# A gate's second product placed inside the first chunk of a chunked recurrence

### What does this kernel compute?

```python
def rwkv7_time_mix(h, mix, w_r, w_k, w_v, w_o, w0, w1, w2, a0, a1, a2, g1, g2, ...):
    ...
    r = xr @ w_r
    k = xk @ w_k
    v = xv @ w_v
    ...
    g = jax.nn.sigmoid(xg @ g1) @ g2          # g2 is 160 x 1024: the gate's second product
    ...
    y = wkv7_scan(rh, decay, kh, vh, -kk, kk * ah)
    ...
    return ((yn + bonus) * g) @ w_o           # the gate is used behind the recurrence
```

### What does the change do?

TensorE issues the eight tiles of the gate's second product inside chunk 0: tile 0 behind `first(0)`, 1 ahead of `doubled(0, 0)`, 2 ahead of `doubled(0, 2)`, 3 ahead of level 3, 4 and 5 ahead of `doubled(0, 3)`, 6 ahead of level 4, 7 behind it. ScalarE's copies out of PSUM move with them. The preparation of the two or three weight chunks beyond the gate's (`ahead`) goes behind chunk 0's last level on both engines. On VectorE the second operation of `first(c + 1)` goes from level 1 to level 2's end, and the eight `decayed` pairs, four in level 2 and four in level 3 before, come as two, three and three, one link later each.

```diff
 TensorE
-            for k in range(KT):
+            def gate(k):
                 b = opened()
                 if k == 0:
                     pe.wait_ge(s_gpl, 2)
...
             first(0)
+            gate(0)
...
+                if c == 0:
+                    gate(1)
                 doubled(c, 0)
...
+                if c == 0:
+                    gate(2)
                 doubled(c, 2)
                 if new:
                     tokens("tb", c + 1, aT)
...
+                if c == 0:
+                    gate(3)
                 off_diagonal(c, 3)
...
+                if c == 0:
+                    gate(4)
+                    gate(5)
                 doubled(c, 3)
...
+                if c == 0:
+                    gate(6)
                 off_diagonal(c, 4)
+                if c == 0:
+                    gate(7)
                 if new:
                     first(c + 1)
 ScalarE
-            for k in range(KT):
-                ahead(("gb", k))
+            upper(last_chunk["gb", KT - 1])
+
+            def gate(k):
                 act.wait_ge(s_mm, done["gb", k])
                 took(("gb", k), act.activation(gT[:, k, :], psum_of("gb", k)[:, 0:T2], ACT.Copy))
...
                 doubled(c, 4)
+                if c == 0:
+                    ahead(("gb", KT - 1))
 VectorE
-            ahead(("gb", KT - 1))
+            lower(last_chunk["gb", KT - 1])
...
                 dve.wait_ge(s_mm, done[name, c])
+                if name == "br" and c == 2:
+                    dve.wait_ge(s_mm, done["gb", KT - 1])
...
             def first(c):
...
-                dve.wait_ge(s_vec, own.n)
-                dve.tensor_tensor(d, d, every(id2[:, 0:n]), ALU.add).then_inc(s_e, 1)
+                entered[c] = own.n
+
+            def with_identity(c):
+                d = EE[:, :, 0:WS[c]]
+                dve.wait_ge(s_vec, entered[c])
+                dve.tensor_tensor(d, d, every(id2[:, 0:WS[c]]), ALU.add).then_inc(s_e, 1)
...
             first(0)
+            with_identity(0)
...
-                if c == 0:
-                    for k in range(4):
-                        decayed(k, 1, s_fd)
                 doubled(c, 2)
+                if new:
+                    with_identity(c + 1)
                 off_diagonal(c, 3)
...
                 if c == 0:
-                    for k in range(4, KT):
+                    for k in range(2):
                         decayed(k, 1, s_fd)
                 doubled(c, 3)
+                if c == 0:
+                    for k in range(2, 5):
+                        decayed(k, 1, s_fd)
                 off_diagonal(c, 4)
+                if c == 0:
+                    for k in range(5, KT):
+                        decayed(k, 1, s_fd)
+                    ahead(("gb", KT - 1))
```

More of the change, by code:

```diff
@@ L2389, in gram @@
                                                           kept, ALU.mult))
+            entered = {}
             def first(c):
```

### Where does the old version spend its time?

One profiled execution on the slowest core, in us unless ns is written; L12 is line 12 of the kernel. 1 busy time (PEld: TensorE's weight loads), 2 busy tenths in 40 slices (PEclk: granted clock), 3 DMA queues, 4 the chain that ended last, 5 costly groups with the idle time before them and its releaser, 6 DMA issues.

```text
span 1646.1 us, 35624 instructions
## 1 busy us (share of the span) xinstructions
PE 1524.5 (93%) x14631; PEld 1450.3 (88%) x14631; DVE 1101.5 (67%) x1628; ACT 830.1 (50%) x1436; POOL 325.7 (20%) x349
## 2 busy tenths in 40 slices
PE   7778999999999968987987999999999997799998
PEld 7775999999999957876767999999999995599998
DVE  6966677757766486975566766556665578577753
ACT  5567644555444348743444444454444444664542
POOL 0604211122111142443201111111111141021100
PEclk9989999999999989999997999999999998899999
DMA  7540455564555533330003555545555531155553
GB/s 249 175 148 1 142 192 182 186 197 154 180 171 184 172 103 112 120 103 4 4 4 102 170 177 169 191 154 182 174 171 181 174 129 64 37 182 188 183 184 124
DMA packets 67697, 235.33 MB, mean 143 GB/s; under 512 B 8272, under 2 KB 11472, under 8 KB 67536
## 3 DMA queue, kind: packets, MB, share of 16 engines
q1 hardware_dynamic: 66096, 231.31, 42.9%
q10 hardware_dynamic: 1440, 1.76, 0.4%
HBM read 230.94 MB, written 1.05 MB: 141 GB/s over the span
## 4 chain that ended last, share of the span: by engine, by line
PE 78%; DVE 12%; issue 5%; ACT 2%; POOL 1%; DMA 0%; DVEq 0%; POOLq 0%; ACTq 0%
PE ps L499 77%; DVE w_lo L1909 2%; PE ps L507 1%; DVE cacc L2035 1%; DVE rs L2439 1%; DVE xraw L2283 1%; PE ps L896 1%; POOL sq L2839 0%; DVE scr L2642 0%; DVE ZZ L2407 0%; ACT w_hi L1288 0%; POOL sR L2829 0%; DVE hn L2271 0%; DVE sR L2138 0%; DVE sR L2143 0%
## 5 line engine op out<-in xcount | busy, mean ns | idle before, releaser
L1909 DVE TENSOR_TENSOR w_lo<-w_raw,w_hi 128x1024 fp32r<-128x1024 f32 x434 | 603.0, 1393 | 79.2 <-ACT w_hi L1288 79.1
L1288 ACT ACTIVATE w_hi<-w_raw 128x1024 fp32r<-128x1024 f32 x434 | 455.9, 1052 | 191.5 <-PE ps L499 181.6
L499 PE MATMUL ps<-x_hi,w_hi 128*128 128x272 f32 (+1 forms) x1800 | 520.8, 289 | 11.9 <-DVE w_lo L1909 11.8
L499 PE MATMUL ps<-x_hi,w_lo 128*128 128x272 f32 (+1 forms) x1800 | 517.2, 287 | 0.0
L499 PE MATMUL ps<-x_lo,w_hi 128*128 128x272 f32 (+1 forms) x1800 | 516.1, 287 | 0.0
L499 PEld LDWEIGHTS ps<-x_hi,w_hi 128*128 128x128 f32 x1800 | 342.0, 190 | 16.8 <-DVE w_lo L1909 12.4
L499 PEld LDWEIGHTS ps<-x_hi,w_lo 128*128 128x128 f32 x1800 | 342.1, 190 | 0.0
L499 PEld LDWEIGHTS ps<-x_lo,w_hi 128*128 128x128 f32 x1800 | 341.6, 190 | 0.3
L499 PE MATMUL ps<-f_prod_hi,w_lo 128*128 128x272 f32 (+1 forms) x880 | 251.0, 285 | 0.0
L499 PE MATMUL ps<-f_prod_hi,w_hi 128*128 128x272 f32 (+1 forms) x880 | 250.7, 285 | 0.0
L499 PE MATMUL ps<-f_prod_lo,w_hi 128*128 128x272 f32 (+1 forms) x880 | 250.2, 284 | 0.0
(11 more groups left out here) (390 smaller groups left out, 2239.8 us busy)
## 6 DMA issues: line engine op xcount, KB each, us to landing
w_raw<-w_dram SPq DMA_DIRECT2D x434, 512.0 KB, 3.4
h<-x_dram SPq DMA_DIRECT2D x4, 256.0 KB, 5.9
out_dram<-h SPq DMA_DIRECT2D x1, 1024.0 KB, 4.7
cs<-consts_dram SPq DMA_DIRECT2D x1, 704.0 KB, 7.6
cs<-consts_dram ACTq DMA_DIRECT2D x1, 552.5 KB, 3.3
cs<-consts_dram SPq DMA_DIRECT2D x1, 436.0 KB, 9.5
cs<-consts_dram SPq DMA_DIRECT2D x1, 400.0 KB, 3.1
Xc<-kcT ACTq DMA_DIRECT2D x2, 128.0 KB, 5.1
```

The lines of the kernel that those rows point to most:

```text
L499: return pe.matmul(o, lhsT, rhs, start=start, stop=stop)
L1288: act.activation(hi_at(n), raw_at(n), ACT.Copy).then_inc(s_hi, 1)
L1909: dve.tensor_tensor(lo_at(n), raw_at(n), hi_at(n).bitcast(F32), ALU.subtract).then_inc(s_lo, 1)
```

### How long did it take before?

| what | us |
|---|---|
| median of 3 runs | 1650.17 (1645.46 to 1652.73) |
| profiled execution, its own time | 1648.09 |
| its span in the trace | 1646.1 |
| TensorE busy | 1524.5 (93%) |
| VectorE busy | 1101.5 (67%) |
| ScalarE busy | 830.1 (50%) |
| 725 to 732 (the gate's block): TensorE busy | 7.00 of 7.00 |
| 738 to 760 (chunk 0's levels): TensorE busy, VectorE busy | 14.91 and 13.86 of 22.00 |
| 760 to 785 (chunk 1's levels): TensorE busy, VectorE busy | 20.92 and 11.77 of 25.00 |

### Did it help?

Change in run time: -0.43%.

| what | before | after |
|---|---|---|
| median of 12 runs, us | 1648.32 (1645.46 to 1653.04) | 1641.76 (1640.30 to 1645.48) |
| ratio to before, 95% interval | | 0.9957 (0.9945 to 0.9970) |
| span of the profiled execution, us | 1646.1 | 1640.7 |
| bonus sum to the first product behind the recurrence, us | 154.18 | 146.22 |

The kernel became 0.43% faster, 6.6 us by the medians and 7.1 by the ratio. The last row of the table is the start of the first `ps<-yp_hi,w_hi` less the start of `ps<-kr,cs` in each trace: the stretch that the change touches became 7.96 us shorter.

The account below looks back on a forecast made before the run. TensorE is first full (gate's block), then chunk 0 is bound by the chain from TensorE over VectorE or ScalarE and back. Gains of 6.6 and 2.75, chunk 1 about even, sum to 9.3 us, less 0.7: 1641.5 us, between 1637 and 1646.5.

Parts of the forecast that it names:

- a gain of over 0.5%: Whole kernel: faster by over 0.5% had a chance of 0.53, within 0.5% 0.44, slower by over 0.5% 0.03.
- 6.6 us from bringing the Gram product forward: Ahead of the recurrence: its first Gram product gains the block's 6.15 us and some 0.5 of 0.65 us idle.
- 2.75 us in chunk 0, 1.5 of it from the clock: Chunk 0: gains 0.7, 0.7, 1.1 and 1.5 from the clock, losses 0.5 and 0.75, in all 2.75 us.
- Tile by tile, each pays by the hole that it meets: Chunk 0: tiles 0 and 1 cost nothing; 2, 3 and 6 gain 0.7, 0.7, 1.1; 4 and 5 lose 0.5, 7 loses 0.75.
- VectorE's order opens the hole of level 2: Chunk 0, level 2: the identity's 1.43 us addition goes, with nearly all the 1.5 us hole; 0.7 gained after tile 2.
- Chunk 1 gains 0.9 us in level 2 and loses as much to the weight halves at its entry: Chunk 1: about 0.9 us gained in its level 2, about as much lost to weight halves at its entry.
- Filled holes should keep the clock up: Chunk 0's end, behind 1.88 us of idle: the slow stretch runs at a higher clock, 1.5 us gained.
- The slower side: Tiles delay each link, 6.15 us return, halves hold up chunk 1, low clock costs 3 us: 1653; over 0.5% slower, chance 0.03.
- allowance of 0.7 for links that meet each other less well: Whole sum: 0.7 us taken off the 9.3 us gain because links may meet each other less well.

### Why the prediction came out right, and where it missed

The forecast was 1641.5 us, the measured median 1641.76. The main cause is the one that it named: 6.15 us of gate products stood as a block in front of the recurrence while TensorE idled for 7.9 us inside chunk 0, and the change put them into that idle time. The Gram product came 6.87 us earlier, chunk 0 idled for 0.24 us instead of 7.9, and chunk 0 still became 2.14 us shorter (28.40 to 26.26 us). The size was not met as well as the time: the forecast took 8.6 us off, and the medians moved by 6.6. The forecast gave its greatest chance, 0.53, to a gain of over 0.5%; measured is 0.43% (0.30% to 0.55%).

- 6.6 us from bringing the Gram product forward: 6.87 us in both traces of the changed kernel. Right; the idle 0.65 us ahead of the block went whole, and not 0.5 of it.
- 2.75 us in chunk 0, 1.5 of it from the clock: 2.14 us. Hole by hole, from start to start of TensorE's products, it is this:

| stretch of chunk 0 | before, us | after, us | gain | forecast |
|---|---|---|---|---|
| first Gram product to level 1's `ZZ` product, tiles 0 and 1 | 12.30 | 12.29 | 0.01 | 0 |
| to level 2's `ZZ` product, tile 2 and VectorE's new order | 5.01 | 4.43 | 0.58 | 0.7 |
| to level 3's transposes, tile 3 | 3.13 | 2.44 | 0.69 | 0.7 |
| to level 3's `ZZ` product, tiles 4 and 5 | 2.19 | 2.79 | -0.60 | -0.5 |
| to level 4's transposes, tile 6 | 2.51 | 1.42 | 1.09 | 1.1 |
| to the last product, tile 7 and the clock | 3.26 | 2.89 | 0.37 | -0.75 + 1.5 |

The starts of the second to the fifth row, before:

```profile
742.85 0.63 PE L499 MATMUL ps<-ZZ,DT 55*55 55x55 f32 x32 [0.24 <-DVE ZZ L2407]
...
747.86 0.63 PE L499 MATMUL ps<-ZZ,DT 55*55 55x55 f32 x32 [1.47 <-DVE ZZ L2407]
...
750.99 0.63 PE L896 MATMUL ps<-cs,DL 128*128 128x128 f32 x4 [1.48 <-DVE DL L2413]
...
753.18 0.63 PE L499 MATMUL ps<-ZZ,DT 55*55 55x55 f32 x32 [1.01 <-DVE ZZ L2407]
```

and after:

```profile
736.15 0.63 PE L499 MATMUL ps<-ZZ,DT 55*55 55x55 f32 x32 [0.24 <-DVE ZZ L2449]
...
740.58 0.63 PE L499 MATMUL ps<-ZZ,DT 55*55 55x55 f32 x32
...
743.02 0.60 PE L898 MATMUL ps<-cs,DL 128*128 128x128 f32 x4
...
745.81 0.63 PE L499 MATMUL ps<-ZZ,DT 55*55 55x55 f32 x32
```

The tiles are the term that was mis-sized: 0.77 us each in the block, but 0.85 to 0.95 from a tile's start to the start of what follows it once they stand between other products, and 1.08 for one (729.32 to 730.17, 748.32 to 749.27, 731.28 to 732.36), 7.25 us for the eight. Tile 7 took 0.95 and the clock gave 1.3 us, and not 0.75 and 1.5.

- Tile by tile, each pays by the hole that it meets, and VectorE's order opens the hole of level 2: the table bears it out, and running the two parts apart shows what each does. With the tiles moved and VectorE's order left as it was, chunk 0 took 28.15 us and the kernel 0.27% less than before (0.14% to 0.40%): the tiles added nothing to the chunk, as they filled its waits and the half-speed stretch at its end, 1.3 us, was gone. With the order alone chunk 0 took 24.62 us and the kernel 0.18% less (0.05% to 0.32%). Together they give 26.26: with VectorE's order changed the waits are too narrow for eight tiles, which then cost 1.64 us, but the sum is still the better one. Wherever the tiles stood in chunk 0, the weight halves had moved too, two roundings on ScalarE and two subtractions on VectorE for later weights, to behind chunk 0's last level or further; moved alone, with all else as before, they gained nothing that shows (1647.5 us, ratio 0.9981 to 1.0011).
- Chunk 1 gains 0.9 us in level 2 and loses as much to the weight halves at its entry: this is the step that failed. The gain was 0.70 us (13.11 to 12.41 from the second ZZ product to the chunk's end). The halves lengthened the wait at chunk 1's first ZZ from 1.01 to 2.05 us, which is the 0.9 and a bit; but behind it TensorE ran at a granted clock of 0.76 over 7 us, two groups took 1.74 and 1.96 us where they take 1.04 and 1.09, and that cost another 1.57 us. With the halves moved on into chunk 1's levels both went, 2.62 and 2.61 us in two traces, and the kernel took 1638.8 and 1639.5 us. So the change as it is gives back 2.6 us, and the prediction had put that at 0.9.
- Filled holes should keep the clock up: only in chunk 0. The kernel before ran at half speed for some 3.4 us at chunk 0's end, the changed one for as long behind chunk 1's entry, so the 1.3 us gained in the one are more than lost in the other, 1.57. The first row is before, the second after:

```profile
755.50:758.90 3.40, 3.21 (x67) 2.91 (x69) 0.72 (x3) 0.60 (x1) 1.07 (x1) 0.50 0.00 0
755.40:758.70 3.30, 3.30 (x48) 2.67 (x40) 0.39 (x1) 0.35 (x1) 0.00 (x0) 0.50 0.43 153
```

- The slower side, that tiles delay every link and the 6.15 us come back: it didn't happen; a variant of it, tiles that cost 1.64 us, did only in a chunk that had just been made 3.78 us shorter.

From the bonus sum, the last product ahead of the gate's block, to the product behind the recurrence the changed kernel is 7.96 us shorter in the first trace: 6.87 + 2.14 - 1.05 - 1.57 + 0.70 from what is told above, + 1.60 in chunk 3, - 0.75 in chunk 2 and chunk 4, + 0.02 behind. The 1.60 us in chunk 3 are not the change's: in a second trace of the same kernel they were absent (29.00 us, as before). Chunk 2 swings as well: it took 23.99 us in the first trace, with two pauses of TensorE of 0.40 and 0.87 us for which the profile shows no cause, 22.63 in the second without them, and 23.51 before with the one of 0.87.

So up to chunk 1's end the change gave 7.1 us, where the forecast had 9.35 before its allowance of 0.7 for links that meet each other less well. The 2.3 us between are 0.6 in chunk 0 and 1.9 in chunk 1 less 0.3 at the Gram product; the allowance covers a third of them, and its reason isn't the one that came. That the time came within 0.3 us all the same is luck: the forecast was counted down from 1650.17 us, the median of 3 runs, and over 12 runs the kernel before takes 1648.32, 1.85 us less. Counted from there it would have been 1639.7.

The span fell by 5.4 us and the touched stretch by 7.96, because of the clock's swings elsewhere: between 1360 and 1430 us, in attention code that the change leaves alone, the changed kernel's first trace loses 2.1 us of its lead at a granted clock of 0.80 against 0.83 (its second trace loses 4.5 us there). The medians' 6.6 lie between.

What stays open: why the half-speed stretch follows the wait at chunk 1's entry in the whole change (both traces) and doesn't with the same wait of 2.05 us and VectorE's old order, or with 2.14 us and the tiles in one block in front. So the wait alone doesn't bring it. It was absent in all four traces in which the wait was 1.0 us.

Here are the two cases side by side in the stretches' rows, first the changed kernel's second trace, in which the block of full work ends at 750:

```profile
728.00:750.00 22.00, 21.71 (x592) 18.69 (x591) 14.93 (x37) 11.16 (x23) 7.97 (x7) 1.00 0.01 4
750.00:757.00 7.00, 4.95 (x114) 4.04 (x108) 2.86 (x6) 2.62 (x6) 0.00 (x0) 0.76 0.45 152
```

and then the kernel with the tiles moved and VectorE's old order, whose clock stays at 1.00 through the same wait; both second rows begin 2.26 us ahead of the first ZZ product:

```profile
730.67:752.67 22.00, 20.33 (x552) 17.33 (x552) 14.79 (x35) 10.24 (x21) 6.45 (x6) 1.00 0.05 11
752.67:759.67 7.00, 4.69 (x172) 3.90 (x166) 3.85 (x9) 3.11 (x6) 0.00 (x0) 1.00 0.38 126
```

The kernel that kept its clock was the less busy one in both stretches, so these rows don't explain it.

The columns are those of the busy times by stretch: length, busy time and instructions of TensorE, its weight loads, VectorE, ScalarE and GpSimd, granted clock, DMA share and rate. 0.76 over 7 us is the mean of a part at the lower level, half of full speed (1.2 GHz), and the rest at the upper (2.4 GHz). The Trainium skill, "TensorE: Matmul & The Clock Gate", Part 1, says that one kernel has a different number of matmuls at the lower clock at its start from run to run. The 29.00 against 27.49 us of chunk 3 in two traces of one kernel are a swing of that kind in the middle of a kernel: the longer one holds a stretch at a granted clock of 0.50, from 801 to 804 us, the shorter one none.

### What carries over to other kernels?

A block of independent products in front of a latency-bound chain is worth as much as the chain has idle time on that engine: list the waits link by link, lay the pieces into them, and count each piece at its price between other work (here 0.91 us on average, not the 0.77 of the block). Look at where the side work of the other engines lands as well, here two roundings of about 1 us and two subtractions of 1.2 us that had been free in the block and cost 2.6 us at the entry of the next chunk, 1.05 as a longer wait and the rest by a half-speed stretch that doesn't follow such a wait in every kernel; work like this goes into the chain's own slack, one piece at a time. Whatever is left of a wait can cost more than its length, if TensorE comes out of it at half speed, so the clock column is read for the stretch behind the wait too. And a forecast of a few us is counted from a median that is known better than that: 3 runs and 12 runs of the same kernel differed here by 1.85 us.

### What did the runs show of the hardware beyond that?

An addition on VectorE with the same shape took 1.43 us (128x440 f32, at 745.59 before) and 0.61 us (at 741.58 after). What differs is what GpSimd did meanwhile: before, it was at its masks, which like the addition read the constants `cs`.

```profile
743.95 4.04 POOL L2901 TENSOR_TENSOR LT<-GB,cs 128x440 f32<-128x440 f32 x3 [4.82 <-DVE GB L2387]
```

After, its masks had ended at 740.96 us:

```profile
737.26 3.70 POOL L2950 TENSOR_TENSOR LT<-GB,cs 128x440 f32<-128x440 f32 x3 [4.77 <-DVE GB L2423]
```

The multiplication at 737.34, inside that stretch, took 1.52 us, and its like at 726.15, which began 0.04 us ahead of the masks, 0.62. The two parts run apart agree: with VectorE's old order and the tiles moved the addition took 1.43 us beside the masks, with the new order alone 0.61 behind them. The Trainium skill, "SBUF — State Buffer", section "SBUF: two separate sides", says that a VectorE instruction with two SBUF inputs and a GpSimd instruction that reads SBUF share a port pair, which the one that starts first holds for its whole length while the other blocks. These rows agree. Moving the addition by one link thus took it off the critical wait and more than halved it; this second effect had not been foreseen.
